# Neighbourhood attention, sixteen heads: another order of transposes, scores and value products on TensorE

## What was changed

In the loop over the steps, TensorE's order was value products of step u-2, scores of step u+2, transposes of step u. It becomes transposes of step u, scores of step u+2, value products of step u-1. The functions themselves, the other engines' lists and all buffers stay as they were.

```diff
@@ -1919,12 +1919,11 @@
             pe.wait_ge(v_ev, C + 2)
             score(1)
             for u in range(AT):
-                if u >= 2:
-                    weigh(u - 2)
+                turn(u)
                 if u + 2 < AT:
                     score(u + 2)
-                turn(u)
-            weigh(AT - 2)
+                if u >= 1:
+                    weigh(u - 1)
             weigh(AT - 1)
             gate_rows(RES_ATT)
```

## The program it belongs to

```python
def neighbourhood_attention(q, k, v, kc, vc, rpb):
    ...
        s_loc = jnp.einsum('bjhd,brjchd->bhjrc', q_r, k_win).astype(jnp.float32) * scale + bias
        s_ctx = jnp.einsum('bjhd,bnhd->bhjn', q_r, kc).astype(jnp.float32) * scale
        logits = jnp.concatenate([s_loc.reshape(B_, H, GRID_W, n_loc), s_ctx], axis=-1)
        p = jax.nn.softmax(logits, axis=-1).astype(v.dtype)
        p_loc = p[..., :n_loc].reshape(B_, H, GRID_W, kr, NA_COLS)
        p_ctx = p[..., n_loc:]
        return (jnp.einsum('bhjrc,brjchd->bjhd', p_loc, v_win)
                + jnp.einsum('bhjn,bnhd->bjhd', p_ctx, vc))
```

## Where the time went without the edit

| what | value |
|---|---|
| time, median of 3 runs | 1921.94 us (1921.25 to 1924.86) |
| profiled execution, its own time / span of its trace | 1920.98 us / 1918.9 us |
| TensorE busy over the span | 97% |
| VectorE / ScalarE busy over the span | 69% / 55% |
| first scores of the attention begin | 757.75 us |
| attention's last value products end | 816.74 us |
| 783 to 803 us: TensorE / VectorE / ScalarE busy | 19.93 / 15.56 / 12.53 us of 20 |
| same stretch: granted TensorE clock | 1.00 |
| a bias slot: last score that reads it ends (782.78 us) to next bias masked in it (792.72 us) | 9.9 us |

### Profiler output for the unedited kernel

How to read it: one execution, slowest core, us unless ns; L and a number is a source line. 1 busy time by engine, 2 the same in 40 slices (tenths; PEclk the granted TensorE clock), 3 DMA queues, 4 the chain that set the end, 5 groups by cost and what they waited for, 6 DMA issues and landing times.

```text
span 1918.9 us, 26291 instructions
## 1 busy us (share of the span) xinstructions
PE 1855.0 (97%) x9825; PEld 1495.5 (78%) x9825; DVE 1331.0 (69%) x1277; ACT 1046.6 (55%) x900; POOL 48.7 (3%) x48
## 2 busy tenths in 40 slices
PE   5999999999999999989999999999999999999997
PEld 2678777777788898768887777888888888888886
DVE  4444654445455544758976678889899899888996
ACT  3222433344443445647655547677776676776764
POOL 0000021000000001300000000000000000000000
PEclk9999999999999999989999999999999999999999
DMA  9653399785864345267967778999999999999993
GB/s 333 226 195 110 133 315 317 253 285 197 285 210 152 123 166 160 59 219 274 376 248 264 263 264 326 381 329 385 353 349 365 336 382 359 336 373 344 368 350 147
DMA packets 271964, 523.22 MB, mean 273 GB/s; under 512 B 32258, under 2 KB 78016, under 8 KB 271872
## 3 DMA queue, kind: packets, MB, share of 16 engines
q1 hardware_dynamic: 270656, 517.91, 76.0%
q0 software_dynamic: 1216, 4.02, 0.5%
HBM read 516.83 MB, written 5.04 MB: 272 GB/s over the span
## 4 chain that ended last, share of the span: by engine, by line
PE 89%; DVE 5%; issue 2%; DMA 1%; ACT 1%; DVEq 1%; SPq 0%; ACTq 0%
PE pg L1651 17%; PE pg L1653 17%; PE pg L1652 17%; PE py L1651 8%; PE py L1653 8%; PE py L1652 8%; DVE lo_gu L945 2%; PE turn_mix L1639 2%; PE py L1959 2%; PE turn_mix L2022 1%; PE turn_mix L1983 1%; PE turn_mix L1646 1%; PE turn_mix L1897 1%; DMA raw_d<-in_we_down_dram 1%; PE py L1914 1%
## 5 line engine op out<-in xcount | busy, mean ns | idle before, releaser
L945 DVE TENSOR_TENSOR lo_gu<-raw_gu,hi_gu 128x2048 fp32r<-128x2048 f32 x302 | 680.6, 2287 | 228.7 <-ACT hi_gu L579 227.9
L579 ACT ACTIVATE hi_gu<-raw_gu 128x2048 fp32r<-128x2048 f32 x302 | 564.6, 1908 | 151.5 <-DMA raw_gu<-in_w_ff_up_dram 71.1
L1651 PE MATMUL pg<-hi_gu,a_hi 128*128 128x512 f32 x1256 | 504.0, 401 | 8.5 <-issue 3.6
L1653 PE MATMUL pg<-lo_gu,a_hi 128*128 128x512 f32 x1256 | 492.1, 392 | 0.0
L1652 PE MATMUL pg<-hi_gu,a_lo 128*128 128x512 f32 x1256 | 490.9, 391 | 0.0
L953 DVE TENSOR_TENSOR lo_d<-raw_d,hi_d 128x2048 fp32r<-128x2048 f32 x132 | 301.6, 2285 | 85.9 <-ACT hi_d L594 85.9
L594 ACT ACTIVATE hi_d<-raw_d 128x2048 fp32r<-128x2048 f32 x132 | 252.3, 1911 | 172.7 <-PE py L1653 106.9
L1651 PEld LDWEIGHTS pg<-hi_gu,a_hi 128*128 128x128 f32 x1256 | 236.6, 188 | 74.4 <-issue 25.4
L1653 PEld LDWEIGHTS pg<-lo_gu,a_hi 128*128 128x128 f32 x1256 | 236.5, 188 | 51.7
L1652 PEld LDWEIGHTS pg<-hi_gu,a_lo 128*128 128x128 f32 x1256 | 237.1, 189 | 46.7 <-issue 0.5
L1651 PE MATMUL py<-hi_d,hT 128*128 128x512 f32 x616 | 243.2, 395 | 0.0
(11 more groups left out here) (327 smaller groups left out, 1745.3 us busy)
## 6 DMA issues: line engine op xcount, KB each, us to landing
raw_gu<-in_we_gate_dram SPq DMA_DIRECT2D x224, 512.0 KB, 5.6
raw_gu<-in_we_up_dram SPq DMA_DIRECT2D x224, 512.0 KB, 6.5
raw_d<-in_we_down_dram SPq DMA_DIRECT2D x112, 1024.0 KB, 6.9
raw_gu<-in_w_mod_dram SPq DMA_DIRECT2D x96, 512.0 KB, 5.8
raw_gu<-in_w_ff_gate_dram SPq DMA_DIRECT2D x44, 512.0 KB, 7.5
raw_gu<-in_w_ff_up_dram SPq DMA_DIRECT2D x44, 512.0 KB, 8.4
raw_d<-in_w_ff_down_dram SPq DMA_DIRECT2D x22, 1024.0 KB, 10.3
raw_gu<-in_w_qkv_dram SPq DMA_DIRECT2D x40, 512.0 KB, 4.7
```

The lines of the kernel that those rows point to most:

```text
L579: act.activation(dst[:, 4 * h:4 * h + 4, :], raw_gu[:, u.raw_slot, 4 * h:4 * h + 4, :], ACT.Copy).then_inc(gu_hi, 1)
L945: dve.tensor_tensor(lo_[:, k, :], raw_gu[:, u.raw_slot, k, :], hi_[:, k, :].bitcast(F32), ALU.subtract).then_inc(gu_lo, 1)
L1651: pe.matmul(dst, a[0], b[0], start=first, stop=False)
L1653: return pe.matmul(dst, a[0], b[1], start=False, stop=last)
```

## On the chip

Change in run time: +0.52%.

The changed kernel took 1931.39 us (median of 5 runs, 1928.23 to 1932.51) against 1921.94 us. The ratio of the runs is 1.0052, with a 95% interval of 1.0041 to 1.0064: slower by about 9.5 us. The traced execution was the fastest of the five, with a span of 1926.3 us against 1918.9 us, so the two traces show 7.4 us of it.

What follows compares the result with a forecast made beforehand. The prediction took TensorE to bound the attention before and a loop of waits after; +7 us in the steps and -1.5 us in the tail, summed as +5.5 to +7, gave 1928.2 us, between 1924.8 and 1933.0.

Steps and rivals of the forecast that it cites:

- What bounds the stage: Attention: TensorE without a gap at 3.33 us per step of two heads before the change; afterwards a closed loop of waits.
- The circle: Attention step after the change: VectorE 1.95, half the transposes 0.51, scores 1.06, two handovers of about 0.1: 3.7 us.
- The two distances: Attention, from the end of a score group to the transposes needing VectorE's copy: 3.3 us before, 1.24 us after.
- The loss over all steps: Attention: 0.5 us more in each of some 14 steps, +7 us.
- The bias: Attention: a bias slot takes about 10 us to refill, allowing no less than about 3.75 us a step.
- The prediction's other reason for rounding up: Attention: ScalarE waits every second step for VectorE's output rows; step taken as 3.8 to 3.85 us.
- The end of the stage: Last scores' end to gate transposes: 8.96 us falls to 7.4, one value product moving ahead of the ScalarE wait: -1.5 us.
- The total: Whole kernel: longer steps and shorter attention tail together, later stages moving one to one: +5.5 to +7 us.

## Looking back

### Why the prediction was right, and which terms were off

The main cause first. The changed kernel took 1931.39 us against 1921.94 us, because TensorE's next transposes wait in every step for VectorE's copy of the previous ones (13 such waits after the change, none before), and that copy stands in VectorE's list behind the scoring of scores which TensorE now delivers later. With VectorE's copy put ahead of the scoring, and nothing else touched, the kernel took 1921.05 us, the same as before (ratio 0.9998, 0.9988 to 1.0008). With TensorE delivering the scores one step earlier instead, it took 1921.03 us.

- **What bounds the stage.** The prediction said that TensorE's own work, 3.33 us a step, sets the attention before the change, and that afterwards a circle of waits does. Right: the 13 steps between the scores of step 2 and of step 15 took 43.07 us before and 50.75 us after, while TensorE's busy time in the whole kernel stayed at 1855 us.
- **The circle.** It was predicted as VectorE's scoring and copy 1.95, half of the transposes 0.51, scores 1.06 and two handovers of 0.1, so 3.7 us, with 3.8 to 3.85 taken in the end. The chain of waits has 1.95 or 1.96, 0.63 and 1.09, with 0.14 from VectorE to TensorE and 0.02 or 0.13 from TensorE to VectorE, and these add up to the steps of 3.84 and 3.94 us. Putting the 1.24 us of value products into the circle gave 5.13 us, as the sum says. The mechanism was right; the piece that was sized too small is the half group of transposes, which takes 0.63 us after a wait against 0.51 us in an unbroken stream, and in every second step the handovers, 0.27 us against 0.2. The two distances that the prediction gave between a group of scores and the transposes that need the copy, 3.3 us before and 1.24 after, reach to the first half of the transposes only. To the second half, which is the one that waits, they are 3.8 and 1.75 us by the same pieces; its sum does not use them.
- **The loss over all steps.** Predicted as about 0.5 us in 14 steps, +7 us; measured 7.68 us over 13.
- **The bias.** The prediction gave a floor of about 3.75 us from the refill of a bias slot, and used it to round the step up. It does not set the step: with three quarters of the bias traffic left out, the steps stayed at 3.83 and 3.95 us and the attention at 65.88 us against 66.00. The prediction's other reason for rounding up, ScalarE's wait for VectorE's output rows, is not in the circle either. So it was luck that the rounding brought the number closer. The bias was near, though: the chain of waits of the changed kernel runs once through its loads and mask pass (785.96 to 796.35 us), at a cost of 0.1 us in the one step that waited, and of 0.3 us in a second trace.
- **The end of the stage.** Predicted as -1.5 us, since a value product moves ahead of the last wait for ScalarE. Measured from the end of the last scores to the gate transposes: 8.96 us before, 8.64 us after, so -0.3 us. This is the step that missed, in its size and in its reason. No value product moves ahead of that wait: in both orders the last two of them follow the last transposes. What left the stretch is one group of transposes, 1.02 us, which now stands ahead of the last scores; waiting took most of its place, since the last transposes start when a chain over VectorE and ScalarE ends, 5.25 us after the last scores against 5.55 before. After its scoring and its copy VectorE writes the output rows; ScalarE waits for them, copies them, does the last exponentials and then its own copy. The chain of waits of the changed kernel shows that order (start us, us, what):

```profile
817.17 0.54 DVE raw_gu L1255
...
818.12 0.44 DVE raw_gu L1266
...
818.91 0.89 ACT raw_gu L767 x3
...
820.33 0.49 ACT raw_gu L774
820.83 0.14 issue
820.97 1.06 PE turn_mix L1897 x8
```

  TensorE idled 1.02 us in front of those transposes before the change and 1.2 us after it, and 0.3 us more in the split group of transposes ahead of them.
- **The total.** The sum was +5.5 to +7 us, and the two traces differ by 7.0 us in the attention and 7.4 us in all. The medians differ by 9.45 us in the first set of runs and by 7.9 us in a second one. The traces understate the difference: those of the changed kernel are of its fastest executions (1928.23 and 1928.03 us), that of the kernel before (1920.98 us) is 1.45 us above the fastest of its 32 runs, which lie between 1919.53 and 1927.37 us with a median of 1921.7. Over all runs it is 8.65 us between the medians (1930.4 us for the 10 runs of the changed kernel) and 8.5 us between the lowest. From the low end of the sum, +5.5, one comes to the 7.4 us of the traces with 1.2 us more at the end of the stage, 0.7 more in the steps, 0.35 less at its start and 0.4 more outside it; the prediction named no term for the last two, nor for the 2 us by which the median lies above the traces. The slower runs of the changed kernel had the lower mean granted clocks (six at 0.986 and 0.987 took 1931.2 us on average, three at 0.989 and 0.990 took 1928.8 us). In the one slower execution of this loop that was traced, with the bias traffic cut down (span 1928.0 us), the attention was no longer but began at 759.90 us and not at 758.36, and the granted clock of the first 100 us was 0.88 against 0.90. That these 2 us always lie ahead of the attention was not shown.

### What to carry to other kernels

When work moves in one engine's list, follow the others' lists too: an engine takes its entries in order, so an entry that now waits longer holds up everything behind it, though that could run. Write down the circle (whose output frees whose buffer) with its durations, and compare its sum with the busiest engine's work per step; the larger one is the step: here 3.84 to 3.94 us against 3.33 us, and with the value products inside the circle 5.13 us. Order alone can also close a circle through a buffer, as when the value products came two steps behind: 4.22 us. Where a circle is the larger, there are two cheap cures: to put the entry whose input is already there ahead of the one that waits, or to produce the late input a step earlier; either brought back the whole loss here.

### What the runs showed of the hardware

**Handovers.** TensorE starts 0.14 us after VectorE or ScalarE has ended, as the chains show. By the timeline, VectorE started 0.04 us after scores of odd steps and 0.16 us after those of even steps (784.52 against 784.48, 788.47 against 788.31); by the chain, which places TensorE's ends a little later, 0.02 and 0.13 us. In even steps its list has one more wait, for the bias, ahead of the scoring; that this makes the 0.1 us, and with it the two step lengths 3.84 and 3.94, was not tried. The Trainium skill, "Perfetto Trace Analysis", section "Summary: the profiler window per engine type", says that semaphore propagation lies outside the profiled windows of VectorE, ScalarE and TensorE and that TensorE's end is an estimate. The 0.14 us without a busy engine agree with the first. No run here shows the second; by it, the small differences after TensorE's end are to be read with care.

**The clock at the start of the stage.** TensorE waits for the first exponentials there, in these two traces between about 761 and 762.6 us. In four of the eight traced kernels the granted clock then fell, and in four it did not. The stretch from 762 to 766 us, the kernel before first, then the changed one:

```profile
762.00:766.00 4.00, 3.37 (x15) 2.54 (x16) 1.60 (x6) 2.13 (x7) 0.74 (x1) 0.57 0.29 63
```

```profile
762.00:766.00 4.00, 3.00 (x20) 1.95 (x20) 1.96 (x8) 3.10 (x10) 1.31 (x1) 1.00 0.22 47
```

At 0.57, which is mostly the level of 1.2 GHz and not 2.4, a group of scores took 2.08 us and one of transposes 1.66 us, against 1.09 us and, in two halves with a wait for exponentials between them, 1.32 us at 1.00. The idle time ahead was 1.79 us before the change and 1.12 us after it. But that is not what decides: the kernel with VectorE's copy first has the same TensorE list as the changed one and the same 1.12 us of idle time, and it got 0.59 there. Its scores of step 2 ended 8.01 us after the stage had begun, those of the changed kernel at 1.00 after 6.61 us: 1.4 us for the clock. The kernel before, at 0.57, took 6.96 us. So the 0.35 us that the start of the stage gives back in the changed kernel's trace come from the clock; with the clock fallen in both, the start is 1.05 us longer with the changed order. This may be a part of what the medians show beyond the traces; in how many of the untraced runs the clock fell there is not known. The Trainium skill, "TensorE: Matmul & The Clock Gate", Part 1, says that how many matmuls run cold at a kernel's start varies from run to run; the traces here agree in kind, for a pause in the middle of a kernel.
